# Differential attention's scores from stacked rounded halves of queries and keys, with rotation partners 32 rows apart

## The chip, the cores and the metric

One core of a Trainium2 chip. The metric is the device time of one execution in microseconds. A core has TensorE (PE) for products, VectorE (DVE), ScalarE (ACT) and GpSimd (POOL) for the rest, and SyncE (SP), which here issues most of the transfers. Each engine runs its own list of instructions in order, and the lists are tied by semaphores that the kernel sets by hand.

## The reference, cut to what matters

Two blocks follow each other over 512 tokens of width 1024, in fp32. The change touches the attention at the start of the first block: rotated queries and keys, two scores per head of 64 columns each, and the difference of two softmaxes.

```python
p_lat = a_lat @ mix_w_in[e] + mix_b_in[e]
q_l = _axial_rope(_split_q(p_lat), row, col)
k_l, v_l = _split_kv(p_lat[..., KV_START:HY_START])
k_l = _axial_rope(k_l, row, col)
...
k_all = jnp.concatenate([k_c, k_l], axis=1)
...
s = jnp.einsum("bqhcd,bkhcd->bhcqk", q, k, preferred_element_type=jnp.float32) * (ATT_QK_DIM ** -0.5)
p = jax.nn.softmax(s, axis=-1)
w = p[:, :, 0] - lam * p[:, :, 1]
return jnp.einsum("bhqk,bkhd->bqhd", w.astype(v.dtype), v)
...
def rot(xa, pos):
    ...
    x1, x2 = xa[..., :n_freq], xa[..., n_freq:]
    return jnp.concatenate([x1 * cos - x2 * sin, x1 * sin + x2 * cos], axis=-1)
```

There are 4 heads with 2 halves (c) of 64 columns, 512 queries, and 512 + 256 keys (the 256 of the context). `rot` exchanges partners that lie 16 columns apart. Beside the attention, the block computes a hyena branch (a short convolution over 3 tokens, then a long one by a spectrum), and both go through one output product. Then come MLPs, a pooling mixer, and in the second block gated recurrences, a causal attention and a gated feed-forward part, none of which the change touches.

## The kernel before, in words

**Weights.** A weight tile comes from memory in fp32 by SP. ACT makes its rounded high part (`split_hi`, L1468), DVE the rest (`split_lo`, L2081), and PE adds three rounded products for each tile (`three`, L780 to L782). The stages of the first mixer are `mixed[0]` to `mixed[4]`: queries (2 slots), keys and the context's keys (2), values (2), hyena (6, four PE chunks each, L1011) and the output product (4). ACT takes each result out of PSUM into one of two `staging` tiles (L1570, L1579, L1582, L1595), and DVE works on it from there.

**Rotation.** For each of the eight tiles of 128 rows by 512 tokens (queries and keys, one for each head) DVE's `rope` (L2046) shuffles rows within groups of 32, multiplies the tile by the cosines and the shuffled one by the signed sines, and adds them.

**Around the queries.** Between the first slot of queries and the first of keys, ACT and DVE also work on the context's norm: a square root on ACT (L1378), a reciprocal on DVE (L2361), then the context's modulated tiles. DVE makes the modulation rows (`modulation`, L2118) between the stages, from tiles that POOL loads.

**Attention.** The 16 steps `steps1` are 4 heads of 4 blocks of 128 queries. `scores1` (L946) makes fp32 products of 128 rows; so that only one half of 64 rows counts, POOL (`pad_queries`, L695) has made a second query tile (`q_second`) with zeros in the other half. DVE takes the maximum (`max1`, L2404), ACT the exponentials (`exps1`, L1609), DVE combines both halves (`combine1`, L2429 to L2435), PE transposes the result (L1126) and ACT copies it back (L1693). `values1` (L965) follows once a head is through; then sums of squares (`osum1`, L974), their root on ACT (L1623, and L1625 behind it), its reciprocal on DVE (`inverse_root`, L1922) and `head1`.

**The order of work.** All three engines run through the same sixteen steps, with a table `plan` that names fill work for each step: chunks of the hyena slots up to step 4, then the turning of its columns (L1027), the filter's angles (L1036) and taps (L1053), and the spectra (L1067). ACT takes their results (L1595, L1648, L1663), and DVE makes the short convolution (`hy_conv`, L2414 to L2418) and the filter's angle (`filter_angle`, L2059 to L2074). In step n, PE issues the scores of step n + 1, and DVE and ACT their maximum and exponentials. So the scores of head 1 are issued in step 3, those of head 2 in step 7 and those of head 3 in step 11.

Of the kernel before, what the change touches and what calls it, by code (L numbers as in the profile page):

```python
# [6 lines left out]
D, T, C = 1024, 512, 256  # L7
# [178 lines left out]
def build(nc, a, out):  # L186
# [5 lines left out]
    with ctx:  # L192
# [13 lines left out]

        h = place("residual", [P, KD, T])
# [71 lines left out]
        q_bias = cols[:, 24:28]  # L279
        ps = ctx.enter_context(nc.psum_tensor("psum", [P, 8, T], f32))  # L280
# [14 lines left out]
        def L(name):  # L295

            return S(name, 16)
# [159 lines left out]
        q_second = [big[:, 31, :], big[:, 30, :]] + [place("q_second%d" % hd, [P, T], at=xz_at + 4 * hd * T)[:] for hd in (2, 3)]  # L457
# [14 lines left out]
        hidden1, hidden2 = big[:, 27, 0:256], big[:, 31, 0:256]  # L472
# [57 lines left out]
        def _(eng):  # L530
# [39 lines left out]
            load(causal[:], a["causal"], "causal_loaded")  # L570
# [23 lines left out]
            load_slot(out1, 1)  # L594
            eng.wait_ge(S("conv_out").sem, 4)
# [70 lines left out]
        def _(eng):  # L666
# [28 lines left out]
            def pad_queries(hd):  # L695

                if hd < 2:
                    eng.wait_ge(staging_used.sem, mixed[3].staged0 if hd else 1)
                else:
                    eng.wait_ge(slot_done.sem, mixed[4].slot0)  # L700
                second = q_second[hd]
                me.count(g.tensor_copy(second[64:128], big[64:128, hd, :]).then_inc(me.done.sem, 1), me.done)
                me.count(g.memset(second[0:64], 0.0).then_inc(me.done.sem, 1), me.done)
                eng.wait_ge(*me.own())
                me.count(g.memset(big[64:128, hd, :], 0.0).then_inc(S("q_padded").sem, 1), S("q_padded"))
                eng.wait_ge(*me.own())

            def load_columns(stages):

                for st in stages:  # L710
                    for s in range(st.slots):
                        for layer, m, n in st.ada.get(s, ()):
# [5 lines left out]
                            if n == 8:  # L718
                                pad_queries(0)
# [20 lines left out]
            for hd in range(1, HEADS1):  # L740
                pad_queries(hd)
# [21 lines left out]
        def _(eng):  # L763
# [596 lines left out]
        def _(eng):  # L1360
# [315 lines left out]
            for n, (hd, q) in enumerate(steps1):  # L1676
# [24 lines left out]
                if hd and q == 1:  # L1701
                    oroot1(hd - 1)
# [1282 lines left out]
```

## Time and profile before

| | us |
|---|---|
| median of 3 runs | 2501.75 |
| lowest and highest | 2497.91 and 2502.03 |
| span of the profiled execution, first to last instruction | 2495.9 |
| median less that span | 5.85 |
| PE busy | 2433.6 (98%) |
| DVE busy | 1708.5 (68%) |
| ACT busy | 991.9 (40%) |
| POOL busy | 164.0 (7%) |

The profile is of one execution, and only its span is given for it, not its device time; the span is the time from the first to the last instruction, and what is around it is in the device time alone. Busy shares say how much of the span an engine worked; a row of a timeline gives the start from the beginning of the span, the length, the engine, the line and the tile, and in brackets the idle time of that engine just before and what ended it. A row with xN stands for N instructions one behind the other.

### The profile page before, as it was taken

The page shows a single profiled execution, that of the slowest core. Times are in us where ns is not written, and L with a number is a line of the kernel's source. Part 1 is how long each engine was busy: PE and PEld are TensorE (multiplying, and loading weights), DVE is VectorE, ACT ScalarE, POOL GpSimd, SP SyncE. Part 2 cuts the span into 40 slices and gives each one's busy share as a digit, 9 for nine tenths or more (in the row PEclk, how much of TensorE's full clock was granted, in tenths as well). Part 3 has the DMA queues.
Part 4 walks back from the last instruction along what each step waited for, and adds up shares of the span by engine and source line. Part 5 has one row for each costly group of instructions (what it writes and reads, how often), then busy time and mean ns, then how long its engine had stood idle before and what let it go on. Part 6 is the DMA issues. An engine that isn't in the chain of part 4 may idle for free.

```text
span 2495.9 us, 28198 instructions
## 1 busy us (share of the span) xinstructions
PE 2433.6 (98%) x11057; PEld 1952.2 (78%) x11057; DVE 1708.5 (68%) x2247; ACT 991.9 (40%) x1332; POOL 164.0 (7%) x236
## 2 busy tenths in 40 slices
PE   7999899999999999999999999999999999999998
PEld 4876368888888888888778788888877787888887
DVE  7985687865658955668987785554699876733334
ACT  4244334522423522333855443122348554421221
POOL 0100240000000000000000000000001000000000
PEclk9999999999999999999999999999999999999999
DMA  8431003555552454553211235554532112223222
GB/s 331 174 115 59 17 30 119 191 182 202 177 208 82 161 182 164 173 174 125 91 62 56 79 107 163 175 185 150 178 120 78 53 47 85 101 78 117 87 89 86
DMA packets 67291, 315.42 MB, mean 126 GB/s; under 512 B 7223, under 2 KB 14775, under 8 KB 45144
## 3 DMA queue, kind: packets, MB, share of 16 engines
q1 hardware_dynamic: 41816, 221.34, 25.6%
q0 software_dynamic: 25344, 92.29, 11.5%
q8 instruction: 88, 1.44, 0.2%
q14 instruction: 43, 0.35, 0.0%
HBM read 311.50 MB, written 2.10 MB: 126 GB/s over the span
## 4 chain that ended last, share of the span: by engine, by line
PE 80%; DVE 11%; ACT 3%; issue 3%; DMA 2%; SPq 0%; POOL 0%; DVEq 0%; ACTq 0%
PE psum L780 22%; PE psum L782 22%; PE psum L781 22%; PE psum L1286 3%; PE psum L1011 2%; PE psum L1271 1%; DVE w_lo L2081 1%; DMA big<-in_ada_first 1%; PE psum L1067 1%; PE psum L1157 1%; PE psum L954 1%; DMA w_raw<-in_w 1%; PE psum L1342 1%; ACT w_hi L1468 1%; DVE cols L2404 1%
## 5 line engine op out<-in xcount | busy, mean ns | idle before, releaser
L2081 DVE TENSOR_TENSOR w_lo<-w_raw,w_hi 128x2048 fp32r<-128x2048 f32 (+1 forms) x192 | 419.0, 2183 | 320.7 <-ACT w_hi L1468 318.2
L780 PE MATMUL psum<-x_hi,w_hi 128*128 128x512 f32 x1568 | 617.0, 393 | 7.4 <-DVE w_lo L2081 5.3
L782 PE MATMUL psum<-x_hi,w_lo 128*128 128x512 f32 x1568 | 610.3, 389 | 0.0
L781 PE MATMUL psum<-x_lo,w_hi 128*128 128x512 f32 x1568 | 610.1, 389 | 0.0
L1468 ACT ACTIVATE w_hi<-w_raw 128x2048 fp32r<-128x2048 f32 (+1 forms) x192 | 350.5, 1825 | 490.2 <-DMA w_raw<-in_w 489.5
L781 PE MATMUL psum<-hidden_lo,w_hi 128*128 128x512 f32 (+1 forms) x971 | 375.4, 387 | 0.0
L780 PEld LDWEIGHTS psum<-x_hi,w_hi 128*128 128x128 f32 x1568 | 294.4, 188 | 73.4 <-DVE w_lo L2081 8.9
L780 PE MATMUL psum<-hidden_hi,w_hi 128*128 128x512 f32 (+1 forms) x907 | 351.2, 387 | 0.0
L782 PE MATMUL psum<-hidden_hi,w_lo 128*128 128x512 f32 (+1 forms) x907 | 350.5, 386 | 0.0
L781 PEld LDWEIGHTS psum<-x_lo,w_hi 128*128 128x128 f32 x1568 | 294.4, 188 | 63.6 <-issue 3.1
L782 PEld LDWEIGHTS psum<-x_hi,w_lo 128*128 128x128 f32 x1568 | 294.3, 188 | 61.3
L781 PEld LDWEIGHTS psum<-hidden_lo,w_hi 128*128 128x128 f32 x971 | 182.4, 188 | 37.5 <-issue 0.7
L2118 DVE CUSTOM_DVE_ANT_0 ada_w<-ada_w,cond_row,vec 128x1024 f32<-128x1024 f32 x158 | 203.5, 1288 | 10.8 <-DMA ada_w<-in_ada 4.5
L780 PEld LDWEIGHTS psum<-hidden_hi,w_hi 128*128 128x128 f32 x907 | 170.3, 188 | 34.8 <-issue 0.2
L782 PEld LDWEIGHTS psum<-hidden_hi,w_lo 128*128 128x128 f32 x907 | 170.3, 188 | 34.5
L727 POOL DMA_DIRECT2D ada_w<-in_ada x158 | 83.6, 529 | 1282.6 <-DVE mods L2118 1061.7
L2192 DVE TENSOR_TENSOR t<-psum,staging 128x512 f32<-128x512 f32 x40 | 27.6, 691 | 96.4 <-ACT staging L1540 96.4
L2208 DVE SCALAR_TENSOR_TENSOR residual<-psum,mods,residual 128x512 f32<-128x512 f32 x63 | 47.2, 749 | 57.5 <-PE psum L782 57.3
L1540 ACT ACTIVATE staging<-psum 128x512 f32<-128x512 f32 x40 | 23.9, 597 | 157.3 <-PE psum L782 157.3
L1413 ACT ACTIVATE squares<-residual 128x512 f32<-128x512 f32 x48 | 30.1, 628 | 119.7 <-DVE residual L2208 75.3
L2182 DVE TENSOR_TENSOR t<-staging 128x512 f32<-128x512 f32 x64 | 44.3, 691 | 44.1 <-ACT staging L1530 42.8
L1530 ACT ACTIVATE staging<-psum 128x512 f32<-128x512 f32 x56 | 33.1, 591 | 99.4 <-PE psum L782 94.4
(496 smaller groups left out, 3440.8 us busy)
## 6 DMA issues: line engine op xcount, KB each, us to landing
w_raw<-in_w SPq DMA_DIRECT2D x160, 1024.0 KB, 4.9
ada_w<-in_ada POOLq DMA_DIRECT2D x158, 512.0 KB, 3.9
w_raw<-in_w SPq DMA_DIRECT2D x32, 704.0 KB, 4.0
big<-in_ada POOLq DMA_DIRECT2D x18, 512.0 KB, 5.4
big<-in_ada_first SPq DMA_DIRECT2D x8, 1024.0 KB, 13.0
extra<-in_w_uq SPq DMA_DIRECT2D x8, 384.0 KB, 3.2
residual<-in_xT SPq DMA_DIRECT2D x2, 1024.0 KB, 6.8
cond_row<-in_c_row SPq DMA_DIRECT2D x4, 512.0 KB, 4.7
```

What stands on the lines that cost most here:

```text
L727: eng.dma_start(place_of_n, a["ada%d" % layer][m - LATE_AT if layer == 0 else m]).then_inc(loaded.sem, 16)
L780: mm(o, w_h, x_h, start=first, stop=False)
L781: mm(o, w_h, x_l, start=False, stop=False)
L782: return mm(o, w_l, x_h, start=False, stop=last)
L1011: ins = mm(B(7), (wl if which == 2 else wh)[:, ring_at[g], w], (xl if which == 1 else xh)[:, k, :], start=i == 0, stop=i == 3 * KD - 1)
L1286: ins = mm(B(1), (wl if which == 2 else wh)[:, ring_at[g], w], (xl if which == 1 else xh)[:, k, :], start=i == 0, stop=i == 3 * KD - 1)
L1468: act(wh[:, r, 0:st.floats], raw[:, r, 0:st.floats], ACT.Copy).then_inc(w_hi_ready.sem, 1)
L1530: ins = act(staging[:, q % 2, :], B(2 * r + o), ACT.Relu)
L2081: v.tensor_tensor(wl[:, r, 0:n], raw[:, r, 0:n], wh[:, r, 0:n].bitcast(f32), ALU.subtract).then_inc(w_split.sem, 1)
L2118: me.count(v.tensor_tensor_reduce(at_n, at_n, cond_row[:], 1.0, V("ada_b%d" % layer, m), ALU.mult, ALU.add, mods[:, layer % 2, m:m + 1]).t ...
L2182: used(v.tensor_tensor(t1[:], staging[:, q % 2, :], staging[:, q % 2, :], ALU.mult), q, wait=True)
L2208: me.count(v.scalar_tensor_tensor(h[:, s, :], B(2 * r), mods[:, buf, col + s:col + s + 1], h[:, s, :], ALU.mult, ALU.add).then_inc(taken.s ...
```

## The change

It has six parts.

1. The host lays the columns of queries and keys, their biases and the tables of cosines and sines in another order, so that rotation partners are 32 rows apart. The exchanged tile is made by ACT: `turn_halves` copies four groups of 32 rows, right behind the copy out of PSUM, for each of the eight tiles. DVE's `rope_turned` has three operations left and no shuffle.
2. The scores are rounded products. For half c, one product on 128 rows takes the queries' high part, written twice one above the other, against keys of which the rows of c are the high part and the other 64 rows the low part; a second product on 64 rows takes the queries' low part against the keys' high part. Each is done for 512 and for 256 keys, so there are four products in place of two.
3. `split1` on ACT copies the high parts (queries: four copies of 64 rows by 512; keys: two of 64 rows by 768), and `low1` on DVE subtracts for the low parts (two of 64 by 512, two of 64 by 768). Head 0 has them around the second slot of values. The other heads have them at the end of a step of the attention, by the table `SPLIT_BEHIND`: head 1 behind steps 1 (queries) and 2 (keys), head 2 behind 5 and 6, head 3 behind 9 and 10. PE waits for them at the first scores of a head.
4. `pad_queries` and its three operations for each head on POOL are gone.
5. The new tiles lie where the residual x is kept, so x is loaded a second time, two transfers of 1 MB on SP behind the last scores, and DVE waits for it before the output's sum.
6. Two small loads share a semaphore, and the second hidden tile of the filter moves to another place.

```diff
@@ scores
-                    eng.wait_ge(S("q_padded").sem, hd + 1)
+                    eng.wait_ge(S("split1").sem, 2 * hd + 2)
                 for c in parts:
                     eng.wait_ge(S("exp1").sem, max(0, 2 * (n - 1) + c + 1))
-                    queries = (q_second[hd] if c else big[:, hd, :])[:, q * P:(q + 1) * P]
-                    mm(ps[:, 2 * c, :], queries, KT1[:, hd, 0:T], start=True, stop=True)
-                    me.count(mm(ps[:, 2 * c + 1, 0:C], queries, KT1[:, hd, T:KEYS1],
-                                start=True, stop=True).then_inc(S("scores1").sem, 1), S("scores1"))
+                    rows, keys = slice(64 * c, 64 * c + 64), key_sets[hd % 2][c]
+                    both, low = q_twice[hd][c][:, q * P:(q + 1) * P], q_low[hd][rows, q * P:(q + 1) * P]
+                    for dst, t in ((ps[:, 2 * c, :], slice(0, T)), (ps[:, 2 * c + 1, 0:C], slice(T, KEYS1))):
+                        mm(dst, both, keys[:, t], start=True, stop=False)
+                        ins = mm(dst, low, keys[rows, t], start=False, stop=True)
+                    me.count(ins.then_inc(S("scores1").sem, 1), S("scores1"))
@@ ACT
+            def turn_halves(q, src, n):
+                eng.wait_ge(evacuated.sem, q + 1)
+                for i in range(4):
+                    j = i ^ 1
+                    ins = act(turned_tiles[n % 2][32 * i:32 * i + 32], src[32 * j:32 * j + 32], ACT.Copy)
+                ins.then_inc(S("turned_halves").sem, 1)
...
+            def split1(hd, what):
+                if hd == 0:
+                    eng.wait_ge(staging_used.sem, mixed[2].staged0)
+                if hd >= 2:
+                    eng.wait_ge(S("scores1").sem, 8 * (hd - 1))
+                if what == "q":
+                    for c in range(2):
+                        for half in range(2):
+                            ins = act(q_twice[hd][c][64 * half:64 * half + 64], big[64 * c:64 * c + 64, hd, :], ACT.Copy)
+                else:
+                    for c in range(2):
+                        rows = slice(64 * c, 64 * c + 64)
+                        ins = act(key_sets[hd % 2][c][rows], KT1[rows, hd, :], ACT.Copy)
+                ins.then_inc(S("halves1").sem, 1)
@@ DVE
+            def low1(hd, what):
+                eng.wait_ge(S("halves1").sem, 2 * hd + 1 + (what == "k"))
+                for c in range(2):
+                    rows, others = slice(64 * c, 64 * c + 64), slice(64 - 64 * c, 128 - 64 * c)
+                    if what == "q":
+                        ins = v.tensor_tensor(q_low[hd][rows], big[rows, hd, :], q_twice[hd][c][rows].bitcast(f32), ALU.subtract)
+                    else:
+                        keys = key_sets[hd % 2][c]
+                        ins = v.tensor_tensor(keys[others], KT1[rows, hd, :], keys[rows].bitcast(f32), ALU.subtract)
...
@@ ACT and DVE, at the end of each step n
+                if n in SPLIT_BEHIND:
+                    split1(*SPLIT_BEHIND[n])
...
+                if n in SPLIT_BEHIND:
+                    low1(*SPLIT_BEHIND[n])
@@ the table
+        SPLIT_BEHIND = {1: (1, "q"), 2: (1, "k"), 5: (2, "q"), 6: (2, "k"), 9: (3, "q"), 10: (3, "k")}
@@ SP
+            eng.wait_ge(S("scores1").sem, 2 * len(steps1))
+            for half in range(2):
+                k4 = slice(4 * half, 4 * half + 4)
+                load(h[:, k4, :], a["xT"].rearrange("(k p) t -> p k t", p=P)[:, k4, :], "x_loaded%d" % half)
```

Where instructions moved, the lists of an engine read as follows; the line numbers of the changed kernel are some 7 to 60 higher. First ACT after the first slot of queries: the two copies out of PSUM into `staging`, the square root for the context's norm (`rstd`, 128x256) and what is behind it. Before:

```order
L1570 ACTIVATE staging<-psum,cols 128x512 [waits slot_done]
L1570 ACTIVATE staging<-psum,cols 128x512
L1378 ACTIVATE rstd<-psum,cols 128x256 [waits norm_summed]
L1576 ACTIVATE ctx_hi<-ctx_mod,mods_ctx 128x256 [waits y_ready] x8
```

And now, with `turned_99` and `turned_100` as the exchanged tiles:

```order
L1577 ACTIVATE staging<-psum,cols 128x512 [waits slot_done]
L1477 ACTIVATE turned_99<-staging 32x512 [waits evacuated]
L1477 ACTIVATE turned_99<-staging 32x512 x3
L1577 ACTIVATE staging<-psum,cols 128x512
L1477 ACTIVATE turned_100<-staging 32x512 [waits evacuated]
L1477 ACTIVATE turned_100<-staging 32x512 x3
L1375 ACTIVATE rstd<-psum,cols 128x256 [waits norm_summed]
L1583 ACTIVATE ctx_hi<-ctx_mod,mods_ctx 128x256 [waits y_ready] x8
```

Eight copies of 32 rows now stand ahead of the root.

Second, DVE at the end of step 2, behind that step's last convolution: the filter's angle (`t_70` and `rstd`), and the two maxima for the first block of head 1 (`cols<-psum`). Before:

```order
L2063 TENSOR_SCALAR t_70<-t_70 128x256 [waits vector_done]
L2065 SCALAR_TENSOR_TENSOR rstd<-t_70,rstd 128x256 [waits vector_done]
L2067 SCALAR_TENSOR_TENSOR rstd<-t_70,rstd 128x256 [waits vector_done]
L2069 SCALAR_TENSOR_TENSOR rstd<-t_70,rstd 128x256 [waits vector_done]
L2074 TENSOR_SCALAR rstd<-rstd 128x256 [waits vector_done]
L2404 TENSOR_REDUCE cols<-psum 128x1 [waits scores1,angles]
L2404 TENSOR_REDUCE cols<-psum 128x1 [waits scores1,negmax1]
L2429 RECIPROCAL cols<-cols 128x2 [waits exp1,negmax1]
```

And now, with `keys_136` and `keys_137` as head 1's stacked keys:

```order
L2103 TENSOR_SCALAR t_70<-t_70 128x256 [waits vector_done]
L2105 SCALAR_TENSOR_TENSOR rstd<-t_70,rstd 128x256 [waits vector_done]
L2107 SCALAR_TENSOR_TENSOR rstd<-t_70,rstd 128x256 [waits vector_done]
L2109 SCALAR_TENSOR_TENSOR rstd<-t_70,rstd 128x256 [waits vector_done]
L2114 TENSOR_SCALAR rstd<-rstd 128x256 [waits vector_done]
L2443 TENSOR_TENSOR keys_136<-big,keys_136 64x768 [waits halves1,angles]
L2443 TENSOR_TENSOR keys_137<-big,keys_137 64x768
L2462 TENSOR_REDUCE cols<-psum 128x1 [waits scores1,split1]
L2462 TENSOR_REDUCE cols<-psum 128x1 [waits scores1,negmax1]
L2487 RECIPROCAL cols<-cols 128x2 [waits exp1,negmax1]
```

Two subtractions, which wait for ACT's copies, stand ahead of the maxima, behind the convolution and the angle.

Third, ACT from step 5 to step 6: the last copies of step 5 (`small`, `ring_f_61`), the root for head 0's output (`rstd`, `warm`) and the first exponential of step 7 (`extra`, with a table load ahead of it). Before:

```order
L1693 ACTIVATE small<-psum 128x6x128 [waits turns1,fill_read]
L1648 ACTIVATE ring_f_61<-psum 128x4x128 [waits fill_out,turned1]
L1623 ACT_TABLE_LOAD [waits root_used,fill_out]
L1623 ACTIVATE rstd<-psum,cols 128x512 [waits fill_read]
L1625 ACTIVATE warm<-cols 128x1 [waits fill_read]
L1609 ACT_TABLE_LOAD [waits turns1,negmax1]
L1609 ACTIVATE extra,cols<-psum,cols 128x768 [waits root_ready]
L1663 ACTIVATE ring_f_61<-psum 128x512 [waits fill_out,exp1]
```

And now, with `q_twice_138` and `q_twice_139` as the doubled queries of head 2:

```order
L1722 ACTIVATE small<-psum 128x6x128 [waits turns1,fill_read]
L1677 ACTIVATE ring_f_61<-psum 128x4x128 [waits fill_out,turned1]
L1652 ACT_TABLE_LOAD [waits root_used,fill_out]
L1652 ACTIVATE rstd<-psum,cols 128x512 [waits fill_read]
L1654 ACTIVATE warm<-cols 128x1 [waits fill_read]
L1599 ACTIVATE q_twice_138<-big 64x512 [waits scores1,root_ready]
L1599 ACTIVATE q_twice_138<-big 64x512
L1599 ACTIVATE q_twice_139<-big 64x512 x2
L1638 ACT_TABLE_LOAD [waits turns1]
L1638 ACTIVATE extra,cols<-psum,cols 128x768 [waits negmax1]
L1692 ACTIVATE ring_f_61<-psum 128x512 [waits fill_out,exp1]
```

Four copies stand ahead of the exponential, and the table load, which waited for the transposes and the maximum, now waits for the transposes alone.

## Rows read from the trace of the kernel before

**Rows 1.** Windows: busy us (instructions) of PE, PEld, DVE, ACT, POOL; clock, DMA.
```profile
180.00:210.00 30.00, 29.55 (x128) 22.51 (x128) 24.83 (x36) 15.02 (x21) 0.00 (x0) 1.00 0.18 65
```

**Rows 2.** Timeline of PE, step 0: start, us, engine, line, operation.
```profile
146.44 1.02 PE L954 MATMUL psum<-big 128*128 128x512 f32 x2
147.73 1.02 PE L954 MATMUL psum<-big 128*128 128x512 f32 x2
```

**Rows 3.** Chain that ended last, a piece of step 1: start us, us, what.
```profile
160.38 2.77 PE psum L1011 x12
```

**Rows 4.** Timeline of PE, step 8: a 64-row product between 128-row ones.
```profile
268.47 1.12 PE L1053 MATMUL psum<-staging,big 64*128 64x512 f32 x2
269.52 1.12 PE L954 MATMUL psum<-big,q_second 128*128 128x512 f32 x2
270.48 0.59 PE L955 MATMUL psum<-big,q_second 128*128 128x256 f32 x2
```

**Rows 5.** Timeline of ACT and DVE after the first slot of queries.
```profile
56.17 1.24 ACT L1570 ACTIVATE staging<-psum,cols 128x512 f32<-128x512 f32 x2
57.30 0.47 ACT L1378 ACTIVATE rstd<-psum,cols 128x256 f32<-128x256 f32 x1
58.57 1.75 DVE L2361 RECIPROCAL rstd<-rstd 128x256 f32<-128x256 f32 x1
71.40 0.74 DVE L2048 STREAM_SHUFFLE t<-staging 128x512 f32<-128x512 f32 x1
```

**Rows 6.** Timeline of PE, start of the second slot of keys.
```profile
82.62 0.50 PE L780 MATMUL psum<-x_hi,w_hi 128*128 128x512 f32 x1 [2.56 <-DVE w_lo L2081]
```

**Rows 7.** Instructions of one line: ns min/median/max, first and last start.
```profile
L1836 ACT ACTIVATE rope_first<-w_raw x4: 627/628/631, 1286.1 to 2012.9; 64x512 fp32r<-64x512 f32 x4
L2728 DVE TENSOR_TENSOR rope_first<-w_raw,rope_first x4: 687/687/690, 1288.3 to 2018.1; 64x512 fp32r<-64x512 f32 x4
```

**Rows 8.** Timeline of PE, ACT and DVE from step 2 to step 3.
```profile
200.89 1.02 PE L954 MATMUL psum<-big 128*128 128x512 f32 x2
210.54 0.47 PE L1011 MATMUL psum<-x_hi,w_hi 128*128 128x512 f32 x1 [0.71 <-ACT staging L1595]
201.09 0.69 ACT L1595 ACTIVATE staging<-psum,vec 128x512 f32<-128x512 f32 x1 [3.08 <-PE psum L1011]
201.81 0.55 DVE L2414 TENSOR_SCALAR big<-staging,vec 128x512 f32<-128x512 f32 x1 [0.94 <-ACT staging L1595]
206.65 1.95 DVE L2404 TENSOR_REDUCE cols<-psum 128x1 f32<-128x768 f32 x2
```

**Rows 9.** Timeline of ACT from step 5 to step 6.
```profile
243.33 0.20 ACT L1625 ACTIVATE warm<-cols 128x1 f32<-128x1 f32 x1
244.94 1.28 ACT L1609 ACT_TABLE_LOAD   x1 [1.41 <-DVE cols L2404]
```

**Rows 10.** Timeline of PE and ACT from step 6 to step 7.
```profile
255.19 1.02 PE L954 MATMUL psum<-big 128*128 128x512 f32 x2
255.45 0.60 ACT L1663 ACTIVATE big<-psum 128x512 f32<-128x512 f32 x1 [2.13 <-PE psum L1067]
```

**Rows 11.** Timeline of ACT and DVE from step 9 to step 10.
```profile
294.48 0.20 ACT L1625 ACTIVATE warm<-cols 128x1 f32<-128x1 f32 x1
294.89 0.96 DVE L2404 TENSOR_REDUCE cols<-psum 128x1 f32<-128x768 f32 x1 [3.69 <-PE psum L955]
296.49 0.69 DVE L2470 TENSOR_TENSOR t<-psum,w_raw 128x512 f32<-128x512 f32 x1 [0.64 <-PE psum L1053]
```

**Rows 12.** Timeline of DVE and PE from step 10 to step 11.
```profile
302.78 3.35 DVE L1922 RECIPROCAL rstd<-rstd 128x512 f32<-128x512 f32 x1
303.17 1.02 PE L954 MATMUL psum<-big 128*128 128x512 f32 x2
```

**Rows 13.** Windows behind a long wait of PE in step 10.
```profile
291.30:294.00 2.70, 2.70 (x5) 1.26 (x6) 0.00 (x0) 1.52 (x2) 0.00 (x0) 0.71 0.00 0
294.00:296.30 2.30, 2.30 (x4) 0.56 (x3) 0.96 (x1) 1.03 (x3) 0.00 (x0) 0.60 0.00 0
```

More of the change, by code:

```diff
@@ L279, in build @@
         q_bias = cols[:, 24:28]
+        turned_tiles = [place("turned%d" % i, [P, T], at=h_at + 4 * T * (6 + i))[:] for i in range(2)]
         ps = ctx.enter_context(nc.psum_tensor("psum", [P, 8, T], f32))
@@ L456, in build @@
         LRU_W = small[:, 0:4, :].rearrange("p a t -> p (a t)").rearrange("p (g n) -> p g n", g=16)
-        q_second = [big[:, 31, :], big[:, 30, :]] + [place("q_second%d" % hd, [P, T], at=xz_at + 4 * hd * T)[:] for hd in (2, 3)]
+        key_sets = [[rounded("keys%d%d" % (i, c), h_at + 4 * (3 * T * i + KEYS1 * c), KEYS1) for c in range(2)] for i in range(2)]
+        twice = [rounded("q_twice%d" % c, h_at + 4 * T * (6 + c)) for c in range(2)]
+        q_twice = [twice, [rounded("q_twice1%d" % c, big_tile(30 + c)) for c in range(2)],
+                   twice, [rounded("q_twice3%d" % c, xz_at + 4 * T * (2 + c)) for c in range(2)]]
+        q_low = [rounded("q_low%d" % hd, big_tile(hd)) for hd in range(HEADS1)]
+        SPLIT_BEHIND = {1: (1, "q"), 2: (1, "k"), 5: (2, "q"), 6: (2, "k"), 9: (3, "q"), 10: (3, "k")}
         steps1 = [(hd, q) for hd in range(HEADS1) for q in range(T // P)]
@@ L569, in _ @@
             load(ident[:], a["ident"], "ident_loaded")
-            load(causal[:], a["causal"], "causal_loaded")
+            load(causal[:], a["causal"], "ident_loaded")
             load_stage(mixed[1], 1)
@@ L693, in product @@
                 eng.wait_ge(*me.own())
[L695 to L706, printed above, removed]
             def load_columns(stages):
@@ L1488, in evacuate @@
                     fn(s, o, g % 2, staging[:, q % 2, :]).then_inc(evacuated.sem, 1)
+                    if st in mixed[0:2] and o < 2:
+                        turn_halves(q, staging[:, q % 2, :], 2 * (g - mixed[0].slot0) + o)
             def stage(st, fn):
@@ L2055, in rope, with rope_turned @@
                 return ins
+            def rope_turned(dst, src, turned, n):
+                cos, sin = big[:, 28, :], big[:, 29, :]
+                me.count(v.tensor_tensor(sq[:, 1, :], src, cos, ALU.mult).then_inc(me.done.sem, 1), me.done)
+                eng.wait_ge(S("turned_halves").sem, n + 1)
+                me.count(v.tensor_tensor(t1[:], turned, sin, ALU.mult).then_inc(me.done.sem, 1), me.done)
+                eng.wait_ge(*me.own())
+                return v.tensor_tensor(dst, t1[:], sq[:, 1, :], ALU.add)
             def reduce_angle(dst, x, turn, scratch, p=P):
@@ L2388, in _ @@
                     if o < 2:
[L2389 removed]
+                        staged(mixed[1], s, o, lambda x, q: used(rope_turned(KT1[:, hd, 0:T], x, turned_tiles[o % 2], 4 + 2 * s + o), q))
                     else:
@@ L2392, in _ @@
                 modulation(mixed[1], s)
+            def low1(hd, what):
[7 more added lines that the diff above has]
+                        ins = v.tensor_tensor(keys[others], KT1[rows, hd, :], keys[rows].bitcast(f32), ALU.subtract)
+                    done = S("split1") if c else me.done
+                    me.count(ins.then_inc(done.sem, 1), done)
+                eng.wait_ge(*me.own())
             for s in range(2):
@@ L2579, in _ @@
             eng.wait_ge(*me.own())
+            for half in range(2):
+                eng.wait_ge(L("x_loaded%d" % half).sem, 32)
             add_out(mixed[4], (0, 16), sites[0])
@@ L2911, in layouts @@
             ws += [w1[:, r], w2[r]]
-    order = np.concatenate([np.arange(0, 16), np.arange(32, 48), np.arange(16, 32), np.arange(48, 64)])
     for n in range(2):
```

36 lines of the change are left out of this document (20 added, 16 removed).

## The prediction

> **What bounds the kernel now.** I read the busy shares and the 40 slices first: PE is at work nearly all the time, so what counts is where PE's work shrinks and where PE has to wait. Then the windows over the attention, since every edit but one lies there. In [rows 1] PE is busy 29.55 of 30 us: up to step 4 of the sixteen attention steps PE is full and any wait of it is a loss. From step 5 on the filler products are used up, and the chain of waits goes scores, maximum (DVE), exponential (ACT), combination (DVE), transposes (PE), copy (ACT). There a delay of any of the three engines moves all that follows. Last came the timelines of PE, ACT and DVE around each place where the diff puts a new step. Behind the attention nothing waits for a fixed time, so what is lost there reaches the end.
>
> **The scores.** A half of one step now takes 147.73 − 146.44 = 1.29 us [rows 2]. In its place stand four rounded products, two of 512 columns and two of 256. Twelve rounded products of 512 columns take 2.77 us [rows 3], so one takes 0.23 and one of 256 about 0.12: 0.70 in all, if the weights load under them. But two of the four stand on 64 rows between others on 128. Where the present kernel does that [rows 4], the pair over 64 rows takes 1.05 us and the pair on 128 rows behind it 0.96, while the same pair takes two thirds of a half, 0.86, in [rows 2]. That is 0.19 us for the switch from 128 rows to 64, if all of it is the switch's, and 0.10 for the way back. A half has two of each; at 0.10 it takes 0.70 + 0.40 = 1.10, a gain of 0.19, at 0.19 it takes 1.46, a loss of 0.17, and without a cost of the switch the gain would be 0.59. I take 0.10, since the 64-row pair there reads another tile too. I count 24 of the 32 halves, as some fall beside waits of PE: **−4.5 us**, between +4 and −14.
>
> The Trainium skill (TensorE: Matmul & The Clock Gate, Part 3, The mechanism) says that a weight load overlaps products in flight only if it goes to other groups of rows. By that all four loads would stand bare. The trace does not agree for equal groups: the products in [rows 3] follow each other every 0.23 us, each with a new 128-row load.
>
> **Rotation, and the first lows (until step 0).** Eight shuffles leave DVE, 8 × 0.74 = 5.9 us [rows 5]. ACT gets four copies of 32 rows for each of eight tiles; a copy of 512 columns on 64 rows takes 0.63 [rows 7], and I take the same for 32 rows. ACT works in order, so the eight copies of the first slot, 5.0 us, stand ahead of the root of the context's norm, whose square root starts at 57.30 now. DVE's reciprocal behind it starts at 58.57 with 0.8 us in hand, so it comes 4.2 us later. PE waits for DVE at the second slot of keys (82.62, w_lo [rows 6]); by then two of the shuffles are saved, 4.2 − 1.5 = +2.7. Behind it DVE gets the lows of head 0: two subtractions of 64x512 at 0.69 [rows 7], and two of 64x768, half as many columns again, 1.02 each, 3.4 in all. They stand ahead of five modulation rows. DVE's whole count is 4.2 − 5.9 + 3.4 = +1.7; PE's is 2.7 + 3.4 = +6.1. **+4 us**, the middle.
>
> **Keys of head 1, step 2 to 3.** POOL made the padded queries early, off everybody's path. Now PE's first scores of head 1 wait for DVE's subtraction, which stands at the end of DVE's step 2: behind the low half of a weight tile, a convolution that starts when ACT takes its tile (201.09, done 201.81), and the reduction of the filter's angle. These end where DVE now starts the maximum of head 1, at 206.65 [rows 8]. Two subtractions of 1.02 make it 208.7. PE starts these scores at 200.89 [rows 8]: a wait of 7.8 us in a stretch in which PE is full. The wait of 0.71 at 210.54 goes with it: **+7.1**. For less than 5 the convolution and the angle (201.81 to 206.65) would have to stand behind the subtraction, which they don't. The queries' part of head 1, a step before, lies beside PE's filler: nothing, as long as PE has chunks to do; without that cover it is 4 × 0.63 + 1.4 = 3.9.
>
> **Queries of head 2, step 5 to 6.** ACT's four copies come behind the root (243.33 + 0.20 = 243.53 [rows 9]) and end at 246.05; DVE subtracts until 247.45, then comes its maximum, 0.96. Now that maximum ends at 244.9. But a table load of 1.28 hangs behind it today (244.94 [rows 9]), which will be done before it. **+2.2** (248.4 − 246.2; without the load's move 3.5).
>
> **Keys of head 2, step 6 to 7.** ACT's spectrum copy ends at 255.45 + 0.60 = 256.05; two copies of 768 columns take 0.63 to 0.94 each, I take 0.8; then 2.04 of subtraction: 259.7, while PE starts these scores at 255.19 [rows 10]. **+4.5** (2.5 if PE is already late itself).
>
> **Queries of head 3, step 9 to 10.** 294.48 + 0.20 + 2.5 + 1.4 + 0.96 = 299.55, where the maximum now ends at 294.89 + 0.96 = 295.85: +3.7 on DVE. PE reaches the same place by the taps (296.49, with 0.64 of waiting [rows 11]). **+3.0**, between 2.4 and 3.7.
>
> **Keys of head 3, step 10 to 11.** DVE's reciprocal ends at 302.78 + 3.35 = 306.13; with 2.04 the keys are ready at 308.2, and PE starts these scores at 303.17 [rows 12]. On PE that is +5.1; but DVE is itself late for their maximum today, so the chain is moved by some **+3.4**.
>
> **The clock.** Behind a wait of PE of some 3 us the granted clock is 0.71 for 2.7 us and 0.60 for 2.3 us [rows 13]: 0.8 + 0.9 = 1.7 us lost, if PE has work for all of that. I count three new waits of such a length (heads 1, 2 and 3), part of it beside other waits: **+4**, between 0 and 10.
>
> **Nothing.** The second load of x, two of 1 MB on SP, is issued behind the last scores, ahead of all that lies between them and the mixer's sum (values, sums of squares, the way back from the spectrum, the output product), and no weight tile stands behind it that PE is short of; if it came late, DVE would stand before that sum and PE with it. The pads of POOL were off the path. The copies of head 0 on ACT lie beside PE's weight products.
>
> Sum: 4 + 7.1 + 2.2 + 4.5 + 3.0 + 3.4 + 4 − 4.5 = 23.7. The profiled execution's span is 2495.9 us, so it would be about 2519.6; the median of the runs stands 5.85 above that span, and I add the same difference to it: 2501.75 + 23.7 = **2525.5 us**, nearly 1% slower.
>
> **Rivals.**
> 1. The switch of 64 and 128 rows costs nothing. Then each half gains 0.59, 24 halves gain 14, and the change costs 23.7 − 9.5 = 14: 2516. For it speaks that loads of 128 rows are hidden [rows 3], against it [rows 4]. Chance 0.18.
> 2. All four weight loads of a half stand bare, and every switch costs the 0.19 of the dearer pair in [rows 4]. A load of 0.19 before each product makes the half 0.70 + 0.76 = 1.46, 0.17 slower than now: +4 in place of −4.5, so 23.7 + 8.5 = 32: 2534. Against it: [rows 3]. Chance 0.08. The rule of the skill named above gives this one.
> 3. The clock falls behind all five waits, and PE has work for the whole of it: 5 × 1.7 = 8.5, and the wait of 7.8 us costs as much again, since nothing shows how far the clock falls behind so long a wait: 4 becomes some 14, 2536. Chance 0.10.
> 4. **Faster**: the keys of a new head are there in time, and the lows lie beside PE's filler. The point from which it decides is 200.89: head 1's keys would have to be done by then, 7.8 us before DVE's order in [rows 8] allows it, and PE would have other work in hand at heads 2 and 3. Then all five waits and the clock go, and rotation +4 stands against −4.5 to −14: −0.5 to −10, about 2493. Chance 0.06.
> 5. No change: only the wait of head 1 stays, the others lie in stretches where PE waits anyway, and the switch costs nothing: 4 + 7.1 − 14 = −3, 2499. Chance 0.04.
>
> **How the numbers follow.** My forecast has 0.54, and the rivals 0.18, 0.08, 0.10, 0.06 and 0.04. The terms' lower ends (rotation +1.7, head 1 +5, keys of head 2 +2.5, no clock loss, free switches) don't all come together; with half of them the sum is about +6, with half of the upper ends about +38. The range is 2507 to 2540: it takes in rivals 1 to 3 and leaves out 4 and 5. A difference of 0.2%, 5 us, is about what a measurement of this kernel can tell from none. Rival 4 is faster by over that, rival 5 is within it, the rest is slower: 0.06, 0.04 and 0.90.
>
> **What would show it.** In the profile of the changed kernel PE waits about 8 us before the first scores of head 1, released by DVE's keys; 4 to 5 us before those of heads 2 and 3; and the granted clock falls behind these. A half of the scores takes 1.1 us. The context's reciprocal starts near 62.8. No shuffle is left ahead of step 0. Wrong would be: PE's wait at head 1 under 3 us (the order of DVE is not what binds), a half of 0.7 or of 1.3 or more, or a DVE that is ready before PE at heads 2 and 3.

## The result and the profile after

The changed kernel takes 2547.62 us (median of 4 runs, 2545.56 to 2548.71), the kernel before 2501.89 beside it: a ratio of 1.0184, 95% interval 1.017 to 1.0199. It is slower by 46 us, where 24 were forecast and 38 was the end of the range. The span of its profiled execution is 2546.9 us, and that execution's own time 2548.71. The page's first lines say that PE works 27 us more than before and waits more:

```profile
span 2546.9 us, 28253 instructions
PE 2460.4 (97%) x11057; PEld 1966.2 (77%) x11057; DVE 1715.8 (67%) x2247; ACT 1029.1 (40%) x1388; POOL 155.6 (6%) x224
```

**A half of the scores**, which was 1.29 us [rows 2]. Timeline of PE in step 0 of the changed kernel:

```profile
150.12 0.39 PE L951 MATMUL psum<-keys,q_twice 128*128 128x512 f32 x1
150.44 0.50 PE L952 MATMUL psum<-keys,q_low 64*128 64x512 f32 x1
150.87 0.38 PE L951 MATMUL psum<-keys,q_twice 128*128 128x256 f32 x1
151.19 0.38 PE L952 MATMUL psum<-keys,q_low 64*128 64x256 f32 x1
151.50 0.50 PE L951 MATMUL psum<-keys,q_twice 128*128 128x512 f32 x1
```

Read the starts, not the lengths, which overlap: four products in 151.50 − 150.12 = 1.38 us. That is not the 1.10 forecast, and 0.09 slower than before; the prediction named a half of 1.3 or more as a sign of being wrong.

**Rotation and the lows of head 0** [rows 5, 6]. Timelines of ACT, DVE and PE, with the last row from the kernel before:

```profile
61.88 0.47 ACT L1375 ACTIVATE rstd<-psum,cols 128x256 f32<-128x256 f32 x1
62.39 1.75 DVE L2401 RECIPROCAL rstd<-rstd 128x256 f32<-128x256 f32 x1 [4.59 <-ACT rstd L1375]
84.34 0.79 PE L775 MATMUL psum<-x_hi,w_hi 128*128 128x512 f32 x1 [5.16 <-DVE w_lo L2121]
155.93 1.95 DVE L2462 TENSOR_REDUCE cols<-psum 128x1 f32<-128x768 f32 x2
161.53 0.80 PE L1008 MATMUL psum<-x_hi,w_hi 128*128 128x512 f32 x1 [1.55 <-ACT staging L1624]
...
150.47 1.95 DVE L2404 TENSOR_REDUCE cols<-psum 128x1 f32<-128x768 f32 x2
```

The root for the context's norm starts at 61.88 in place of 57.30, and PE's wait grows from 2.56 to 5.16 us. Behind that DVE's first maximum comes at 155.93 in place of 150.47, so ACT's exponentials and its next copy out of PSUM are late too, and PE waits another 1.55 us in step 1.

**The three heads** [rows 8 to 12]. Timelines of ACT, DVE and PE around the first scores of heads 1, 2 and 3:

```profile
214.07 1.94 DVE L2443 TENSOR_TENSOR keys<-big,keys 64x768 fp32r<-64x768 f32 x2
216.06 0.80 PE L951 MATMUL psum<-keys,q_twice 128*128 128x512 f32 x1 [7.59 <-DVE keys L2443]
...
260.96 2.55 ACT L1599 ACTIVATE q_twice<-big 64x512 fp32r<-64x512 f32 x4
263.61 1.40 DVE L2440 TENSOR_TENSOR q_low<-big,q_twice 64x512 fp32r<-64x512 f32 x2 [6.50 <-ACT q_twice L1599]
267.71 2.93 PE L1064 MATMUL psum<-ring_f,w_raw 128*128 128x512 f32 x3 [3.71 <-ACT ring_f L1692]
277.27 1.69 ACT L1603 ACTIVATE keys<-big 64x768 fp32r<-64x768 f32 x2
278.72 1.26 POOL L733 TENSOR_TENSOR ring_f<-ring_f,big 128x512 f32<-128x512 f32 x1
279.06 2.72 DVE L2443 TENSOR_TENSOR keys<-big,keys 64x768 fp32r<-64x768 f32 x2 [4.82 <-ACT keys L1603]
281.83 0.79 PE L951 MATMUL psum<-keys,q_twice 128*128 128x512 f32 x1 [5.29 <-DVE keys L2443]
...
333.90 3.75 PE L1064 MATMUL psum<-taps_sum,w_raw 128*128 128x512 f32 x4 [2.92 <-DVE x_mod L2535]
338.02 3.35 DVE L1953 RECIPROCAL rstd<-rstd 128x512 f32<-128x512 f32 x1
341.37 1.70 ACT L1603 ACTIVATE keys<-big 64x768 fp32r<-64x768 f32 x2
343.17 2.71 DVE L2443 TENSOR_TENSOR keys<-big,keys 64x768 fp32r<-64x768 f32 x2 [1.80 <-ACT keys L1603]
345.93 0.79 PE L951 MATMUL psum<-keys,q_twice 128*128 128x512 f32 x1 [5.29 <-DVE keys L2443]
```

The waits of PE for the keys are 7.59, 5.29 and 5.29 us, all released by DVE's subtraction, as the prediction's last part said. What it had not seen stands ahead of them: the queries' split makes PE wait 3.71 us for ACT in step 6, and at head 3 the keys are not late by DVE's reciprocal, which ends at 341.37, but by ACT's copies, which end at 343.07.

**The clock behind the waits.** Windows of PE, PEld, DVE, ACT and POOL with the granted clock (here 0.54, 0.50, 0.50 and 0.55; 0.50 is 1.2 of 2.4 GHz): from the first to the second half of the scores of heads 1, 2 and 3, and from head 3's step before to PE's last product ahead of the wait:

```profile
216.06:223.33 7.27, 7.27 (x16) 4.96 (x17) 0.96 (x1) 0.99 (x2) 0.00 (x0) 0.54 0.00 0
281.83:287.09 5.26, 5.26 (x8) 2.39 (x9) 0.96 (x1) 0.99 (x2) 0.00 (x0) 0.50 0.00 0
345.93:351.19 5.26, 5.26 (x8) 2.39 (x9) 0.96 (x1) 0.99 (x2) 0.00 (x0) 0.50 0.00 0
323.34:340.65 17.31, 14.39 (x26) 6.08 (x24) 9.87 (x12) 9.36 (x14) 0.00 (x0) 0.55 0.19 61
```

The clock is at its lower level in more places than these. Windows behind PE's two early waits and around step 10, all at 0.50:

```profile
84.34:89.64 5.30, 5.30 (x13) 4.14 (x14) 5.12 (x9) 4.73 (x7) 0.00 (x0) 0.50 0.33 134
161.53:164.73 3.20, 3.20 (x8) 2.53 (x9) 3.13 (x3) 0.00 (x0) 0.00 (x0) 0.50 0.00 0
311.50:338.81 27.31, 22.81 (x40) 9.35 (x39) 16.02 (x25) 11.34 (x18) 0.00 (x0) 0.50 0.12 39
```

In the kernel before the clock is 1.00 at the first two places (82.62:87.90 and 156.07:158.93) and 0.91 around step 10 (282.50:301.00). PE has 11057 products in both kernels. Its 27 us more of work are the scores, by an estimate of 0.1 to 0.2 for each of 32 halves 3 to 6 us, and for the rest products at the lower clock.

**A ledger.** Subtracting the start of a product in the kernel before from that of the same product shows where the time is lost. These are the first products of a half of the scores; the versions are those of the next section (us; worked out from the timelines of PE):

| step, half | after | low on 128 rows | splits earlier | queries in gaps | clock held | all edits | head 0 old |
|---|---|---|---|---|---|---|---|
| 0, first | 3.7 | 4.4 | 3.2 | 3.8 | 3.1 | 0.5 | −0.4 |
| 1, second | 6.9 | 7.6 | 4.9 | 7.1 | 4.9 | 4.7 | −0.8 |
| 3, second | 7.3 | 6.8 | 8.2 | 7.4 | 5.2 | 8.4 | 1.2 |
| 4, first (head 1) | 15.2 | 14.4 | 8.6 | 15.3 | 13.1 | 7.7 | 1.2 |
| 4, second | 18.4 | 16.1 | 8.7 | 18.6 | 13.4 | 7.5 | 1.0 |
| 7, second | 16.3 | 11.1 | 12.8 | 16.5 | 13.1 | 6.5 | −2.7 |
| 8, first (head 2) | 26.6 | 22.3 | 12.5 | 21.8 | 22.1 | 5.8 | −3.4 |
| 8, second | 28.9 | 23.3 | 12.7 | 24.1 | 22.0 | 5.5 | −3.7 |
| 10, second | 29.4 | 21.4 | 20.4 | 24.5 | 22.7 | 5.7 | −5.2 |
| 11, second | 32.1 | 23.1 | 23.2 | 25.9 | 25.5 | 6.9 | −2.8 |
| 12, first (head 3) | 42.8 | 33.5 | 25.2 | 33.3 | 35.9 | 9.0 | −1.4 |
| 12, second | 45.0 | 33.9 | 25.4 | 35.6 | 35.8 | 8.7 | −1.7 |
| 15, second | 46.7 | 33.9 | 28.1 | 38.7 | 38.5 | 8.7 | −1.8 |

Each column sets one execution against one. At step 3, second half, the version with the clock held stands 2.1 lower than the changed kernel, ahead of its first edit: PE waits 1.5 us near 161 us in both, but the clock behind that wait is 0.50 in the changed kernel (161.53:164.73) and 1.00 with the clock held (160:166). So differences of some 2 us between columns are not read below.

The column of the changed kernel ends at 46.7. The two spans differ by 2546.9 − 2495.9 = 51.0, so 4.3 us more lie behind the attention. In the versions below, which load x twice as well, that rest runs from −0.1 (all edits) to 6.3 (the exchange alone), so no fixed cost of the second load shows.

### The profile page after: what moved, and what is told of

Its sections match the earlier page's. It is cut to its first block, busy times and chain, and to the rows that moved or that the text cites. A ratio compares the mean times of both kernels' runs of the same rounds, so it can differ in the third digit from the quotient of the medians.

```text
span 2546.9 us, 28253 instructions
## 1 busy us (share of the span) xinstructions
PE 2460.4 (97%) x11057; PEld 1966.2 (77%) x11057; DVE 1715.8 (67%) x2247; ACT 1029.1 (40%) x1388; POOL 155.6 (6%) x224
## 3 DMA queue, kind: packets, MB, share of 16 engines
q1 hardware_dynamic: 42872, 223.44, 25.4%
q8 instruction: 88, 1.44, 0.2%
## 4 chain that ended last, share of the span: by engine, by line
PE 77%; DVE 12%; ACT 5%; issue 3%; DMA 2%; POOL 0%; SPq 0%; DVEq 0%; ACTq 0%
PE psum L775 21%; PE psum L777 21%; PE psum L776 21%; PE psum L1283 3%; PE psum L1008 2%; PE psum L1268 1%; PE psum L1064 1%; DVE w_lo L2121 1%; DMA big<-in_ada_first 1%; DVE squares L2001 1%; PE psum L952 1%; PE psum L1154 1%; DVE x_lo L1996 1%; PE psum L1339 1%; PE psum L962 1%
```

## The experiments

Each version was run beside the kernel before, whose median was 2499.03 to 2500.3 us in these groups. Four main suspects came first, one edit each.

**The low product on all 128 rows.**

```diff
-                    both, low = q_twice[hd][c][:, q * P:(q + 1) * P], q_low[hd][rows, q * P:(q + 1) * P]
+                    both, low = q_twice[hd][c][:, q * P:(q + 1) * P], q_low[hd][:, q * P:(q + 1) * P]
...
-                        ins = mm(dst, low, keys[rows, t], start=False, stop=True)
+                        ins = mm(dst, low, keys[:, t], start=False, stop=True)
```

> The second product of each half of the scores takes all 128 rows of the queries' low tile and of the stacked keys (it adds the other half's low part times the keys' low part, the only difference in what is computed). If the switch between 64 and 128 rows is what bares the weight loads, a half falls from 1.38 us to 0.70 to 0.80, and with 20 to 24 halves on the path the time falls by 8 to 13 us, to about 2537. If rounded products of few columns pay for their weight loads anyway, a half stays at 1.3 or more and the time stays within 2 us.

2535.27 us, ratio 1.0139 (1.0124 to 1.0154). Timeline of PE in its step 0:

```profile
150.83 0.39 PE L951 MATMUL psum<-keys,q_twice 128*128 128x512 f32 x1
151.06 0.39 PE L952 MATMUL psum<-keys,q_low 128*128 128x512 f32 x1
151.28 0.28 PE L951 MATMUL psum<-keys,q_twice 128*128 128x256 f32 x1
151.40 0.28 PE L952 MATMUL psum<-keys,q_low 128*128 128x256 f32 x1
151.51 0.40 PE L951 MATMUL psum<-keys,q_twice 128*128 128x512 f32 x1
```

A half takes 151.51 − 150.83 = 0.68 us, with as many products and as many columns as in the changed kernel's 1.38. So the alternation of 64 and 128 rows is the price, (1.38 − 0.68) / 4 = 0.17 for each product on average, and weight loads of equal rows are hidden, even under 256 columns. From start to start the first product takes 0.09 more than here and each of the next three 0.20 to 0.21, those on 128 rows as much as those on 64. So it is the switch that costs, in both directions, and not the product on 64 rows.

**The splits earlier.**

```diff
-        SPLIT_BEHIND = {1: (1, "q"), 2: (1, "k"), 5: (2, "q"), 6: (2, "k"), 9: (3, "q"), 10: (3, "k")}
+        SPLIT_BEHIND = {0: (1, "q"), 1: (1, "k"), 3: (2, "q"), 4: (2, "k"), 7: (3, "q"), 8: (3, "k")}
```

> The splits of heads 1, 2 and 3 stand one or two steps earlier (behind steps 0 and 1, 3 and 4, 7 and 8), on ACT and on DVE. If their place in the order is the loss, PE's waits of 7.6, 5.3 and 5.3 us ahead of the heads go, and the stretches at a lower clock behind them: 25 to 35 us less, 2513 to 2523. If it is the work itself on ACT and DVE, which is the same, the waits come back elsewhere and it is less than 10 us.

2531.0 us, ratio 1.012 (1.0103 to 1.0137): 16 us less, between the two expectations. PE's three waits for keys are gone (in the ledger, 0.3 of growth at head 1 and none at head 2). But the growth comes back at other steps, 2.9 at step 3, 4 at step 7 and 7.5 at step 10. Timeline of PE in steps 5 and 8, ahead of two of these:

```profile
247.66 1.13 PE L1024 MATMUL psum<-ident,big 128*128 128x128 f32 x4 [4.40 <-ACT ring_f L1677]
...
286.84 2.07 PE L1050 MATMUL psum<-staging,big 64*128 64x512 f32 x2 [2.91 <-DVE squares L2528]
```

Behind step 4 ACT and DVE are in the chain, and a split put in their order is paid wherever PE has no other work.

**The exchange copies later.**

```diff
-                    if st in mixed[0:2] and o < 2:
+                    if st in mixed[0:2] and o < 2 and g > mixed[0].slot0:
...
             first_scale(C, 7, 2)
+            turn_halves(0, staging[:, 0, :], 0)
             for k in range(KD):
...
+            turn_halves(1, staging[:, 1, :], 1)
             row_sigmoid(1)
```

> ACT's eight exchange copies of the first slot of queries move: four behind the root of the context's norm, four behind the eight context tiles. If the root's delay is what makes PE wait 5.2 us at the second slot of keys, that wait falls to 1 to 3 us and the time by 3 to 7 us, to 2541 to 2545. If the whole of ACT's and DVE's work ahead of step 0 binds, it stays within 1 us.

2543.86 us, ratio 1.0177 (1.0162 to 1.0192): 2 to 4 us less by the ratios or the medians, but the intervals of the two ratios overlap, so a gain in time is not shown. PE's wait at the second slot of keys falls from 5.16 to 3.01 us, the upper end of what was expected:

```profile
82.98 0.80 PE L775 MATMUL psum<-x_hi,w_hi 128*128 128x512 f32 x1 [3.01 <-DVE w_lo L2123]
```

**The clock held.**

```diff
                 if q == 0 and 0 in parts:
+                    if hd:
+                        eng.wait_ge(S("exp1").sem, 2 * (n - 1) + 1)
+                        idle_products(30 if hd == 1 else 22, ps[:, 0, 0:P])
                     eng.wait_ge(S("split1").sem, 2 * hd + 2)
```

> Products without use (30 ahead of head 1, 22 ahead of heads 2 and 3) fill most of PE's waits for the keys' low parts; nothing else changes. If the lower clock behind these waits costs what the windows show (3.2, 2.3 and 2.2 us between the two halves of the first step of a head, and more in the step before head 3), the time falls by 6 to 10 us, to 2538 to 2542. If the chain over ACT and DVE binds there and not PE, it stays within 2 us.

2537.96 us, ratio 1.015 (1.0135 to 1.0166): 8 to 10 us less. PE's timeline at head 1: products without use fill the wait, and the scores behind run at full speed.

```profile
206.26 6.86 PE L862 MATMUL psum<-ones 128*128 128x128 f32 x60
...
214.01 0.50 PE L954 MATMUL psum<-keys,q_twice 128*128 128x512 f32 x1 [0.90 <-DVE keys L2446]
```

In the ledger the growth between the two halves falls from 3.2, 2.3 and 2.3 to 0.3, −0.1 and −0.1, so 7.7 us go there; the growth ahead of each head stays.

**The queries apart from the keys.** Only the splits of the queries of heads 2 and 3 move, to where PE makes the values of the head before:

```diff
+                if n in (4, 8):
+                    split1(n // 4 + 1, "q")
...
+                if n in (4, 8):
+                    low1(n // 4 + 1, "q")
```

> Only the splits of the queries of heads 2 and 3 move, to steps 4 and 8; all keys stay where the change has them. If the queries' splits are a delay of their own, ahead of the keys', the growth up to the first scores of head 2 falls from 8.2 us to 5 or 6 and that of head 3 from 13.4 to 8 or 9, in all 6 to 10 us less: 2538 to 2542. If the keys' wait would take up what the queries save, it stays within 3 us.

2538.7 us, ratio 1.0158 (1.0141 to 1.0175). Up to head 2 the growth is 5.3 in place of 10.3 us (7, second half, to 8, first), up to head 3 8.8 in place of 13.4 (10, second, to 12, first). PE's waits for the keys are still 5.30 and 5.29. The queries cost 5.0 and 4.6 us of their own.

**All splits in the gaps.** Heads 2 and 3 as a whole in steps 4 and 8 in the same places; head 1 behind steps 0 and 1 on ACT, and on DVE behind step 0 and ahead of step 2's convolution.

```diff
+                if n in (4, 8):
+                    split1(n // 4 + 1, "q")
+                    split1(n // 4 + 1, "k")
...
+                if n < 2:
+                    split1(1, "qk"[n])
```

> The splits of heads 2 and 3 stand where PE makes the values of the head before (steps 4 and 8, some 5 us in which ACT and DVE idle), head 1's at the ends of steps 0 and 1 on ACT, and on DVE behind step 0 and ahead of step 2's convolution. If the loss is the place in the chain, it beats the version with the splits merely earlier (2531): 2512 to 2522. If the work of the splits lengthens the chain wherever it stands behind step 4, it stays at 2526 or more.

2518.63 us, ratio 1.0078 (1.0063 to 1.0093): 26 to 29 us less than the change, by the ratios or the medians. The place of the splits in the chain is most of the loss.

**These together**, the gaps, the low product on 128 rows and the late copies (the diffs above):

> Three edits together: splits in the gaps, low products on all 128 rows (which add the other half's low part times the keys' low part), and the late exchange copies. If the three losses are apart from each other, their sum against the changed kernel is some 25 to 30, 12 and 3 us: 2500 to 2508, about the kernel before. If they overlap, 2510 or more.

2511.68 us, ratio 1.0043 (1.0028 to 1.0058). The single effects don't add up: the sum would have been near 2503. In the ledger, taken from the fastest of its four executions (2506.29), it starts with 0.5 and reaches 8.4 in step 3: PE waits for ACT's copies into `staging` there, 2.60 us at 158.34 and 3.77 at 186.25, where the kernel before waits 1.44 us at 180.28 alone. That this is because ACT and DVE are no faster than before is argued, not shown.

**The same with shuffles** (the old `rope`, the old order of rows, no exchange copies):

```diff
-                    staged(mixed[0], s, o, lambda x, q: used(rope_turned(big[:, 2 * s + o, :], x, turned_tiles[o % 2], 2 * s + o), q))
+                    staged(mixed[0], s, o, lambda x, q: used(rope(big[:, 2 * s + o, :], x, big[:, 28, :], big[:, 29, :]), q))
```

> As the version with all edits, but with DVE's shuffles and the old order of rows in place of ACT's exchange copies. If the exchange on ACT is worth its 5.9 us of DVE once it stands late, this one is 2 to 5 us slower than the version with all edits; if ACT's copies cost PE as much as the shuffles cost DVE, the two are within 2 us.

2512.16 us, ratio 1.0048 (1.0031 to 1.0065), no difference from the version before it that these intervals, some 4 us to each side, can show. Whether shuffles on DVE or copies on ACT cost more stays open within that.

**The exchange alone**, with fp32 scores and POOL's padded queries (`split1`, `low1` and the new `scores1` undone):

```diff
-                    eng.wait_ge(S("split1").sem, 2 * hd + 2)
+                    eng.wait_ge(S("q_padded").sem, hd + 1)
...
-                    rows, keys = slice(64 * c, 64 * c + 64), key_sets[hd % 2][c]
+                    queries = (q_second[hd] if c else big[:, hd, :])[:, q * P:(q + 1) * P]
```

> The exchange on ACT alone, as the change has it (with the second load of x), and the scores, padded queries and order of the steps as in the kernel before. By the count of the prediction without the lows PE is 2.7 us late at the second slot of keys, and DVE has gained 1.7 us by step 0: between -2 and +3 us against the kernel before. If the second load of x or the copies delay more than that, it is slower by 5 us or more.

2503.58 us, ratio 1.0019 (1.0009 to 1.0028): 2 to 7 us slower than before, between the two expectations. PE waits 5.41 us at the second slot of keys, as in the change, and by step 0 it is 3.9 us late, of which 2.0 are left at step 15.

**The subtractions on POOL.** As with all edits, but POOL does `low1` of heads 1 to 3.

```diff
             load_columns(mixed)
+            low1(1)
+            low1(2)
             for part in range(2):
                 for f in range(2):
                     mirrored(part, f)
+            low1(3)
```

> As the version with all edits (splits in the gaps on ACT, low products on 128 rows, late exchange copies), but the subtractions of heads 1 to 3 run on POOL, which has nothing else to do then. If DVE's time is what is left of the loss behind step 0, the growth of 4.3 us at step 3 and 3 us at step 5 goes: 2500 to 2506. If ACT's copies or POOL's slower operations take its place, it stays above 2509.

2505.82 us, ratio 1.0023 (1.0013 to 1.0033), by the ratios 5 us less than with all edits. The growth at step 5 goes, that at step 3 stays (4.5); the next two versions show the cause of about 2 us of it.

**Head 0 old.** Head 0 keeps its fp32 scores and POOL's pads, and DVE its shuffles; heads 1 to 3 as in the version before.

```diff
+                    if hd == 0:
+                        queries = (q_second0 if c else big[:, hd, :])[:, q * P:(q + 1) * P]
+                        mm(ps[:, 2 * c, :], queries, KT1[:, hd, 0:T], start=True, stop=True)
...
+                        continue
```

> Head 0 keeps the fp32 scores with POOL's padded queries, and the rotation is DVE's shuffle again, so nothing changes up to step 3; heads 1 to 3 have the rounded scores with low products on 128 rows, ACT's splits in the gaps and POOL's subtractions. If the loss lies in the work put ahead of step 0 and on DVE, the faster scores of 24 halves show: 2 to 8 us under the kernel before. If ACT's copies alone cost as much as the scores save, it is within 3 us of the kernel before or slower.

2500.92 us, ratio 1.0002 (0.9993 to 1.0011), no difference from the kernel before. Timelines of POOL and DVE in step 2, and of PE in step 13:

```profile
172.56 2.85 POOL L754 TENSOR_TENSOR q_low<-big,q_twice 64x512 fp32r<-64x512 f32 x2 [40.73 <-ACT q_twice L1632]
172.95 1.25 DVE L2133 TENSOR_SCALAR t<-rstd 128x256 f32<-128x256 f32 x1
174.24 1.32 DVE L2135 TENSOR_SCALAR t<-t 128x256 f32<-128x256 f32 x1
...
316.82 3.53 PE L1099 MATMUL psum<-x_mod,w_raw 128*128 128x512 f32 x4 [2.60 <-ACT ring_f L1723]
```

While POOL subtracts, two operations of DVE take 1.25 and 1.32 in place of 0.29 us, and PE is 2.0 us later at step 3. And of the 0.6 us that each of 24 halves saves on PE, 5.2 stand in the ledger at step 10 and 1.8 at step 15: PE waits for ACT's copies there, as at 316.82, and the clock falls behind that wait (four products in 3.53 us).

**Head 1's queries split a step later**, with its keys, so that POOL's subtraction stands beside other work of DVE.

```diff
-                if n < 2:
-                    split1(1, "qk"[n])
+                if n == 1:
+                    split1(1, "q")
+                    split1(1, "k")
```

> As the version with head 0's old scores, but ACT's splits of head 1's queries move from the end of step 0 to the end of step 1, so that POOL's two subtractions of the queries no longer run beside DVE's reduction of the filter's angle. If POOL's subtraction is what stretched two of DVE's operations there from 0.29 to 1.25 and 1.32 us, these take 0.29 again, the growth of 2.0 us at step 3 goes or moves to step 4, and the time is 0 to 2 us less, 2498 to 2501. If something else stretched them, they stay at 1.2 or more.

2499.43 us, ratio 0.9997 (0.9988 to 1.0006), no difference from the kernel before. Timelines of DVE and POOL:

```profile
174.41 0.29 DVE L2134 TENSOR_SCALAR t<-rstd 128x256 f32<-128x256 f32 x1
174.74 0.29 DVE L2136 TENSOR_SCALAR t<-t 128x256 f32<-128x256 f32 x1
...
190.03 2.84 POOL L754 TENSOR_TENSOR q_low<-big,q_twice 64x512 fp32r<-64x512 f32 x2 [57.87 <-ACT q_twice L1632]
195.30 1.41 DVE L2521 TENSOR_TENSOR cols<-cols 128x1 f32<-128x1 f32 x1
```

The two operations take 0.29 again, PE's growth of 2.0 at step 3 is 0.0, so POOL's subtraction was the cause there. But 2.9 come at step 5: DVE's combination (one column, 1.41 in place of 0.16 us) meets POOL now, which is 1.25 of them; the rest was not followed. No version beat the kernel before.

## Why the prediction was wrong

Its direction and most of its places were right; its sum was half of what came. The scores had the wrong sign, the queries of heads 2 and 3 and the keys of head 3 were followed along the wrong engine, and the clock was counted too seldom and too small. By its own steps, with the growth in the ledger:

| step of the prediction | forecast | measured |
|---|---|---|
| rotation and the lows of head 0 | +4 | +6.9 (to step 1) |
| keys of head 1 | +7.1 | +7.9 |
| queries and keys of head 2 | +2.2 + 4.5 | +10.3 |
| queries and keys of head 3 | +3.0 + 3.4 | +13.4 |
| clock behind three waits | +4 | +7.7 |
| scores (and what is left) | −4.5 | +0.5 |
| sum | +23.7 | +46.7 |

- **Scores: a missed price.** The step "I take 0.10, since the 64-row pair there reads another tile too" failed. A switch costs 0.17 on average, near the 0.19 of the other row of [rows 4]; the low product on 128 rows shows it alone (0.68 against 1.38 us), and is worth 11 to 12 us of time. The sign turned, as rival 2 had it, at a chance of 0.08; but its reason, four bare weight loads, is not what came, as the 0.68 shows.
- **Head 3's keys: the wrong engine.** "so the chain is moved by some +3.4" counted DVE's own lateness off PE's 5.1. PE waited 5.29, as at head 2, because the keys waited for ACT's copies and these for PE's products of the spectrum, the first four of them at 1.2 GHz (333.90, 3.75 us). That 5.29 is near the 5.1 is luck: by the path of the prediction, DVE's reciprocal and 2.04 behind it, the keys would have been there at 343.41, 2.8 us after PE stopped. With the queries moved away 8.8 us of growth are left at head 3.
- **Queries: undervalued.** I priced them by when DVE's maximum ends, 2.2 and 3.0. They cost 5.0 and 4.6. At head 2 PE's products of the spectrum wait for ACT's copy that stands behind the late exponential (267.71, 3.71 us); at head 3 they wait 2.92 us for DVE (333.90), and that wait too is gone with the queries moved. The prediction followed DVE there and stopped at the exponential [rows 9]; the copy behind it on ACT was not followed.
- **The clock: a size, and a count.** The mechanism and its three places were right. Each drop cost 3.2, 2.3 and 2.3, not a part of 1.7, because the granted clock was 0.50 to 0.54 for 5 to 7 us behind these waits, lower than the 0.71 and 0.60 behind the shorter one in [rows 13]. The held clock gave 8 to 10 us back. But "I count three new waits" was too few: the clock is at 0.50 also behind 84.34 and 161.53 and for 27 us around step 10. What it cost there stands in other rows of the table, and except for the first two was not measured apart. Rival 3, at a chance of 0.10, had more of the clock.
- **Rotation: two counts, neither as it came.** That PE's count of 6.1 is near the 6.9 is luck. PE is 1.7 us late at the second slot of keys (84.34 for 82.62) and 4.2 us at 89.63, as the clock is 0.50 in between; the exchange alone makes it 3.9 us late at step 0. In step 1 comes the wait of 1.55 us, and behind it twelve products take 4.34 us in place of 2.86. So about 4 of the 6.9 are the clock's, which this term had at nothing. DVE's first maximum is 5.5 us late, where DVE's whole count was +1.7.
- **Head 1's keys** came as said, 7.9 for 7.1. Of the "nothing" edits the second load of x shows no fixed cost; the pads were not tried apart.

The rule of the Trainium skill (TensorE: Matmul & The Clock Gate, Part 3, The mechanism) that a weight load overlaps only products of other row groups would leave every load bare in the half of 1.38 us and in that of 0.68, as each load shares row groups with the product in flight in both. The 0.68 does not agree with it. The same section lets a load go ahead into a background weight buffer too, and that agrees with the 0.68. What the chip does at the switch itself was not tried.

How the 5.29 us of PE's wait at each head split between ACT's copies, the semaphores and POOL's hold on DVE was not tried; the rows give 1.7 for the copies and 2.7 for the subtraction.

## What to carry to other kernels

Before a step is put into a list of three engines, find the stretch in which each of them waits for another kind of work: the same splits cost 26 to 29 us less with those of heads 2 and 3 in the stretch where PE makes the values of the head before and those of head 1 beside PE's filler. A saving on PE counts only where PE is what others wait for; here 24 halves, 0.6 us faster each, with their splits moved the time by less than can be measured. And price every new wait with the slower clock behind it, from a window behind a wait of the same length, not the long ones alone.

## What was not expected of the hardware

- Products that alternate between 64 and 128 rows pay 0.17 us a product on average (a half of 1.38 us), about 0.20 at each switch in either direction; the same products all on 128 rows, each with its own weights, pay nothing that shows (0.68 us, with 256 columns in 0.11 to 0.12).
- An operation of DVE that starts while POOL subtracts can take as long as POOL's: 0.29 us became 1.25 and 1.32, 0.16 became 1.41, and the keys' two subtractions took 2.72 in place of 1.94 where POOL ran beside them (278.72). The Trainium skill (SBUF — State Buffer, SBUF: two separate sides) says that the two share a pair of ports, which one holds for a whole instruction; these rows agree.
- The same wait of PE can have either clock behind it: 1.55 us ahead of 161.53 with 0.50 behind it in the changed kernel, 1.52 us ahead of 160.95 with 1.00 where the clock is held later on, in two kernels that are alike up to there.
